# Reciprocal RMS by two DMAs through device memory from tile 2 on, and another final norm of the last tile

## What was changed

- For norms of tiles 2 to 15, without the last tile's norms 2 and 3 (54 norms per core), rstd goes from SBUF to a row of device memory by one DMA (128 partitions of 16 bytes), and a second DMA, which waits for the first, reads the row back into all 128 partitions (256 KB). The split, the transposition, the selection matmuls and both copies are left out there.
- For norms 1 to 3 of these, the sums' matmuls take every fourth token as their weights, so that a partition holds four tokens that are next to each other; norm 0 keeps its layout, and the row comes back permuted, which the one reader of it (line 1056) undoes with strided views.
- The last tile's norm 3 sums by matmuls with a 128 by 128 matrix of ones, so the sum stands on all partitions; ScalarE takes the root with the scale and epsilon, VectorE the reciprocal. Both halves' roots wait for the last Tanh, and all its final multiplications are on VectorE.

```diff
--- before.py
+++ after.py
@@ -449,6 +449,8 @@
     out_d = nc.dram_tensor("out", [NT, 128, 8, TT], F32, kind="ExternalOutput").ap()
     wb_d = nc.dram_tensor("wb", [len(UNITS), 128, 4096], BF16, kind="Internal").ap()
 
+    rs_d = nc.dram_tensor("rsd", [4 * NT, TT], F32, kind="Internal").ap()
+
     g = Graph()
     for name, n in KN_NSLOT.items():
         g.pool(name, n, ordered=name not in ("psum", "TG", "st", "rsB"))
@@ -475,7 +477,7 @@
         T["rel"] = sb("rel", [128, N["rel"], 512], F32)
         T["rsB"] = sb("rsB", [128, N["rsB"], 512], F32)
         T["scr"] = sb("scr", [128, N["scr"], 512], F32)
-        T["st"] = sb("st", [128, N["st"], 40], F32)
+        T["st"] = sb("st", [128, N["st"], 34], F32)
         T["hl"] = sb("hl", [128, N["hl"], 128], BF16)
         T["rT"] = sb("rT", [128, N["rT"], 128], BF16)
         T["Sbf"] = sb("Sbf", [128, N["Sbf"], 512], BF16)
@@ -483,7 +485,8 @@
         Sst = sb("Sst", [128, 512], F32)
         ident = sb("ident", [128, 128], BF16)
         sel = sb("sel", [128, 512], BF16)
-        ones = sb("ones", [128, 1], BF16)
+        ones = sb("ones", [128, 128], BF16)
+        epsc = sb("epsc", [128, 1], F32)
         cs = sb("cs_s", [128, C_W], F32)
         bB = sb("bB_s", [128, 512], F32)
         wsTb = sb("wsTb", [128, 512], BF16)
@@ -543,6 +546,7 @@
               [(sI, 1)], [c("sel")], V0)
         g.add({"pool": (0.3, lambda e: e.memset(NEGH[:, :], -0.5))}, [], [const("NEGH")], V0)
         g.add({"pool": (0.3, lambda e: e.memset(ones[:, :], 1.0))}, [], [const("ones")], V0)
+        g.add({"pool": (0.3, lambda e: e.memset(epsc[:, :], EPS))}, [], [const("epsc")], V0)
         g.add({"dve": (TINY, lambda e: e.tensor_scalar(out=csc(C_RET, 4), in0=csc(C_RET, 4), scalar1=0.5 * 128.0 ** 0.5, scalar2=None,
                                                       op0=ALU.mult))}, [c("cs")], [const("reth")], V0 + 1)
         cload("DTm", DTm[:, :], DTm_d[:, :], 14.0, 262144)
@@ -706,6 +710,7 @@
             nb = W // 128
             xreg = (lambda j: [(X[t][j], 0), (X[t][j], 1)]) if half is None else (lambda j: [(X[t][j], "h%d" % half)])
             p, st = g.buf("psum"), g.buf("st")
+            by_dma = t > 1 and half is None and not (t == NT - 1 and which > 1)
             acc = None
             for j in range(4):
                 s = g.buf("sq")
@@ -717,7 +722,7 @@
                         r = None
                         for k in range(2):
                             for b in range(nb):
-                                r = e.matmul(ps(p)[:, b:b + 1], ap(a)[:, k, b * 128:(b + 1) * 128], ones[:, :],
+                                r = e.matmul(ps(p)[:, b:b + 1], ap(a)[:, k, b * 128:(b + 1) * 128], ones[:, 0:1],
                                              start=(j == 0 and k == 0 and b == 0), stop=(j == 3 and k == 1 and b == nb - 1))
                         return r
                     g.add({"pe": (0.055 * 2 * nb, psums)}, [(s, 0), c("ones")], [(p, 0)], vt)
@@ -735,7 +740,10 @@
                 def sums(e, a=acc):
                     r = None
                     for b in range(nb):
-                        r = e.matmul(ps(p)[:, b:b + 1], ap(a)[:, 0, b * 128:(b + 1) * 128], ones[:, :], start=True, stop=True)
+                        col = ap(a)[:, 0, b * 128:(b + 1) * 128]
+                        if by_dma and which:
+                            col = ap(a)[:, 0, :].rearrange("p (n b) -> p b n", b=NB)[:, b, :]
+                        r = e.matmul(ps(p)[:, b:b + 1], col, ones[:, 0:1], start=True, stop=True)
                     return r
                 g.add({"pe": (0.065 * nb, sums)}, [(acc, 0), c("ones")], [(p, 0)], vt)
             g.add({"dve": (TINY, lambda e: e.tensor_scalar(out=stc(st, 0, nb), in0=ps(p)[:, 0:nb], scalar1=1.0 / D,
@@ -755,6 +763,14 @@
                 g.add({"dve": (TINY, lambda e: e.tensor_scalar(out=stc(st, 12, 4), in0=stc(st, 4, 4), scalar1=0.5,
                                                               scalar2=None, op0=ALU.mult))},
                       [(st, "rs")], [(st, "rh")], vt)
+            if by_dma:
+                rb, dr, row = g.buf("rsB"), g.buf(None), rs_d[4 * t + which]
+                g.add({"sp": (0.1, lambda e: e.dma_start(out=row.rearrange("(p b) -> p b", b=4), in_=stc(st, 4, 4)))},
+                      [(st, "rs")], [(dr, 0)], vt, dma=lambda: ("rw", st.slot), nbytes=2048, lat=4.0)
+                g.add({"sp": (0.1, lambda e: e.dma_start(
+                    out=ap(rb), in_=row.rearrange("(o n) -> o n", o=1).partition_broadcast(128).rearrange("a o n -> a (o n)")))},
+                    [(dr, 0)], [(rb, 0)], vt, dma=lambda: ("rb", rb.slot), nbytes=262144, lat=4.0)
+                return st, rb
             hl, rT = g.buf("hl"), g.buf("rT")
             if t < 2 and which == 0:
                 vt = 45.0 + t
@@ -787,6 +803,32 @@
             g.add({"act": (t_act(W), lambda e: e.activation(out=ap(rb)[:, 0:W], in_=ps(p)[:, 0:W], func=AF.Copy))},
                   [(p, 0), (p, 1)], [(rb, 0)], vt)
             return st, rb
+
+        def sum_last(t, vt, c0, W, reg):
+            p = g.buf("psum")
+            for j in range(4):
+                s = g.buf("sq")
+                g.add({"act": (t_act(2 * W), lambda e, s=s, j=j: e.activation(
+                    out=ap(s)[:, :, 0:W], in_=ap(X[t][j])[:, :, c0:c0 + W], func=AF.Square))},
+                      [(X[t][j], reg)], [(s, 0)], vt)
+
+                def bsum(e, s=s, j=j):
+                    r = None
+                    for k in range(2):
+                        r = e.matmul(ps(p)[:, 0:W], ones[:, :], ap(s)[:, k, 0:W], start=(j == 0 and k == 0),
+                                     stop=(j == 3 and k == 1))
+                    return r
+                g.add({"pe": (2 * W * MM / 512, bsum)}, [(s, 0), c("ones")], [(p, 0)], vt)
+            return p
+
+        def rstd_last(p, vt, W, after, ta):
+            rb = g.buf("rsB")
+            g.add({"act": (t_act(W) + ta, lambda e: e.activation(out=ap(rb)[:, 0:W], in_=ps(p)[:, 0:W], func=AF.Sqrt,
+                                                                scale=1.0 / D, bias=epsc[:, :]))},
+                  [(p, 0), c("epsc")] + after, [(rb, 0)], vt)
+            g.add({"dve": (0.17 + W / 960.0, lambda e: e.reciprocal(out=ap(rb)[:, 0:W], in_=ap(rb)[:, 0:W]))},
+                  [(rb, 0)], [(rb, 0)], vt, lock=("dve",))
+            return rb
 
         def cast(t, vt, on_dve=False):
             dst = g.buf("TG")
@@ -1053,7 +1095,13 @@
                 g.add(mmgroup(lambda p=p: ps(p), lambda kc, ks=ks: ap(u)[:, kc, ks],
                               lambda kc: ap(n1)[:, kc, :], 8), UB(u) + m.A1, [(p, 0)], vt.v)
                 ug = g.buf("scr")
-                g.add({"dve": (T512, lambda e, p=p, ug=ug: e.tensor_tensor(out=ap(ug), in0=ps(p), in1=ap(m.rb), op=ALU.mult))},
+                if m.t > 1:
+                    fu = lambda e, p=p, ug=ug: e.tensor_tensor(
+                        out=ap(ug).rearrange("q (b p) -> q b p", b=4), in0=ps(p).rearrange("q (b p) -> q b p", b=4),
+                        in1=ap(m.rb).rearrange("q (p b) -> q b p", b=4), op=ALU.mult)
+                else:
+                    fu = lambda e, p=p, ug=ug: e.tensor_tensor(out=ap(ug), in0=ps(p), in1=ap(m.rb), op=ALU.mult)
+                g.add({"dve": (T512, fu)},
                       [(p, 0), (m.rb, 0)], [(ug, 0)], vt.v)
                 g.add({"act": (t_act(512), lambda e, ug=ug: e.activation(out=ap(ug), in_=ap(ug), func=AF.Gelu_apprx_tanh))},
                       [(ug, 0)], [(ug, 0)], vt.v)
@@ -1230,7 +1278,8 @@
                         in1=ap(rb)[:, None, hs].to_broadcast([128, 2, 256]), op=ALU.mult))},
                         [(p, 0), (rb, 0)], [(gt, 0)], vt.v)
                     g.add({"act": (t_act(512), lambda e, gt=gt: e.activation(out=ap(gt), in_=ap(gt), func=AF.Tanh, scale=0.5))},
-                          [(gt, 0)], [(gt, 0)], vt.v)
+                          [(gt, 0)], [(gt, 0), (gt, "t")], vt.v)
+                    last = (gt, "t")
                     g.add({"pe": (2 * MM, pmm)}, [(pt, 0), c("wple0"), c("wple1")], [(p2, 0)], vt.v)
                     g.add({"dve": (T512, lambda e, p2=p2, gt=gt: e.scalar_tensor_tensor(
                         out=ap(gt), in0=ap(gt), scalar=1.0, in1=ps(p2), op0=ALU.add, op1=ALU.mult))},
@@ -1240,28 +1289,27 @@
                     fa = {"dve": (0.78, fad)} if (half, j) == (1, 3) else {"pool": (P512, fad)}
                     g.add(fa, [(gt, 0), (X[t][j], 0), (X[t][j], 1)], [(X[t][j], hk)], vt.v, lock=("pool", "dve"))
                     vt.adv(10 * MM)
-                fb = norm(t, 3, vt.v + (0 if half else 6), half)[1]
-                vf = vt.v + (0 if half else 30)
+                sums[half] = sum_last(t, vt.v + 2, 256 * half, 256, hk)
+                return last
+
+            def fin_half(half, after, vf):
+                hs = slice(half * 256, half * 256 + 256)
+                hk = "h%d" % half
```

(23 more changed lines are left out.)

## The program it belongs to

```python
def rmsnorm(x, g):
    y = x * rsqrt(mean(x * x, axis=-1, keepdims=True) + 1e-6)
    return y * g

h = rmsnorm(x, g_mix)                                # norm 0
q, k, v, g, u, sv = split(h @ w_in)                  # 1024 -> 3072
y_ret = silu(g) * layernorm(chunk_retention(rotary(q), rotary(k) * 128 ** -0.5, v)) * ret_norm_g
y_sg = spatial_gating(gelu(u), gelu(sv), w_s, b_s, sg_norm_g)
x = x + concat([y_ret, y_sg]) @ w_out
hf = rmsnorm(x, g_ffn) @ w_ff1                       # norm 1, 1024 -> 4096
x = x + square(relu(hf)) @ w_ff2
gate = sigmoid(rmsnorm(x, g_ple) @ w_ple_gate)       # norm 2
x = x + gate * (p @ w_ple)
return rmsnorm(x, g_final)                           # norm 3
```

## The kernel as it stood

| what | value |
|---|---|
| median of 3 runs | 3102.5 us (3099.65 to 3252.79) |
| the profiled execution's own time | 3104.02 us |
| its span (slowest of 8 cores) | 3102.4 us (cores 3093.1 to 3102.4) |
| granted TensorE clock, mean by core | 0.993 to 0.995 |
| TensorE busy | 3030.4 us, 98% |
| VectorE, ScalarE, GpSimd busy | 1874.8, 1191.5, 686.6 us (60%, 38%, 22%) |
| device memory traffic by DMA | 569.73 MB, mean 184 GB/s |

### Profiler output for the unedited kernel

How to read it: one execution, slowest core, us unless ns; L and a number is a source line. 1 busy time by engine, 2 the same in 40 slices (tenths; PEclk the granted TensorE clock), 3 DMA queues, 4 the chain that set the end, 5 groups by cost and what they waited for, 6 DMA issues and landing times.

```text
span 3102.4 us, 46572 instructions; the slowest of 8 cores (3093.1 to 3102.4 us)
## 1 busy us (share of the span) xinstructions
PE 3030.4 (98%) x15385; PEld 1439.7 (46%) x15689; DVE 1874.8 (60%) x3334; ACT 1191.5 (38%) x2052; POOL 686.6 (22%) x616
## 2 busy tenths in 40 slices
PE   6899999999999999999999999999999999999997
PEld 2444444444444444444444444444444444444444
DVE  6855657656566564665756656565565656656454
ACT  6643354433333434334334333333334333333322
POOL 4622122212031220313113031120312203121011
PEclk9999999999999999999999999999999999999999
DMA  9966676646657465474645657456474654745442
GB/s 249 295 215 209 192 224 197 211 148 169 207 150 217 142 186 199 142 216 159 196 161 169 211 150 217 150 166 214 151 210 146 177 195 154 218 141 185 161 166 81
DMA packets 160435, 569.73 MB, mean 184 GB/s; under 512 B 73916, under 2 KB 76092, under 8 KB 110024
## 3 DMA queue, kind: packets, MB, share of 16 engines
q1 hardware_dynamic: 160200, 566.73, 58.4%
HBM read 490.65 MB, written 60.82 MB: 178 GB/s over the span
## 4 chain that ended last, share of the span: by engine, by line
PE 93%; DMA 3%; DVE 1%; issue 1%; SPq 1%; POOL 0%; ACT 0%; DVEq 0%; ACTq 0%; POOLq 0%
PE ps L677 90%; DMA xb<-wf 2%; SPq L519 1%; PE ps L783 0%; PE ps L1215 0%; PE ps L1066 0%; PE ps L907 0%; PE ps L937 0%; PE ps L939 0%; PE ps L949 0%; DMA xb<-pT 0%; DMA out<-xb 0%; PE ps L738 0%; DVE scr L862 0%; POOL hT L1042 0%
## 5 line engine op out<-in xcount | busy, mean ns | idle before, releaser
L677 PE MATMUL ps<-TG,ring 128*128 128x512 bf16 x7444 | 1687.3, 380 | 14.1 <-DVE scr L862 2.2
L677 PEld LDWEIGHTS ps<-TG,ring 128*128 128x128 bf16 x7616 | 739.1, 98 | 876.9 <-issue 13.9
L677 PE MATMUL ps<-hT,ring 128*128 128x512 bf16 x3982 | 914.1, 379 | 5.3
L677 PEld LDWEIGHTS ps<-hT,ring 128*128 128x128 bf16 x4096 | 393.1, 98 | 451.9
L1097 DVE SCALAR_TENSOR_TENSOR rel<-ps,rsB 128x512 f32<-128x512 f32 x512 | 351.8, 690 | 318.7 <-PE ps L677 293.9
L1100 ACT ACTIVATE hT<-rel 128x512 bf16<-128x512 f32 x437 | 274.5, 629 | 675.6 <-DVE rel L1097 591.2
L677 PE MATMUL ps<-ring,TG 128*128 128x512 bf16 x1520 | 362.3, 381 | 5.8 <-DVE scr L862 3.3
L712 ACT ACTIVATE sq<-xb 128x1024 bf16<-128x1024 f32 (+1 forms) x260 | 269.4, 1037 | 168.9 <-POOL xb L1174 42.8
L1116 DVE TENSOR_TENSOR xb<-xb,ps 128x512 f32<-128x512 f32 x288 | 196.3, 683 | 191.3 <-PE ps L677 162.5
L1101 POOL TENSOR_TENSOR hT<-rel 128x512 bf16<-128x512 f32 x75 | 77.9, 1039 | 915.1 <-DVE rel L1097 902.1
L677 PEld LDWEIGHTS ps<-ring,TG 128*128 128x128 bf16 x1536 | 149.2, 98 | 180.5 <-issue 9.1
(11 more groups left out here) (131 smaller groups left out, 2201.0 us busy)
## 6 DMA issues: line engine op xcount, KB each, us to landing
ring<-wb SPq DMA_DIRECT2D x366, 1024.0 KB, 5.5
xb<-wf SPq DMA_DIRECT2D x100, 512.0 KB, 8.6
xb<-xT SPq DMA_DIRECT2D x64, 512.0 KB, 10.0
out<-xb SPq DMA_DIRECT2D x60, 512.0 KB, 9.5
wb<-ring SPq DMA_DIRECT2D x26, 1024.0 KB, 9.6
xb<-ROT SPq DMA_DIRECT2D x16, 512.0 KB, 10.1
xb<-pT SPq DMA_DIRECT2D x16, 512.0 KB, 10.3
TG<-wf SPq DMA_DIRECT2D x4, 512.0 KB, 14.9
```

Source lines behind the costliest of these rows:

```text
L677: r = e.matmul(out(), lhs(k), rhs(k), start=(start + k == 0), stop=(start + k == total - 1))
```

## Measured

The edit hardly moved the run time (-0.35%).

| | before | after |
|---|---|---|
| median | 3102.65 us | 3090.85 us |
| ratio | | 0.9965, 95% interval 0.9952 to 0.9978 |
| span of the profiled execution, mean of 8 cores | 3097.2 us | 3086.1 us |

What follows compares the result with a forecast made beforehand. TensorE was taken to bound the kernel: 3102.5 us, less 15 for matmuls leaving its stream, less 2 at the end, plus 1 for strided weights, gave about 3086 us, range 3073 to 3104.

Steps and rivals of the forecast that it cites:

- The mechanism: Long middle: TensorE bounds, busy 2286.93 of 2300 us; only work leaving its stream, or stalls entering it, change the time.
- matmul term: Long middle: transposing and four selection matmuls leave each of 54 norms, about 0.28 us a norm, 15 us in all.
- Strided weights: Sums' matmuls in the norms: strided weights may cost a little back, 0 to 3 us allowed, 1 in the sum.
- Stalls by the DMAs: Gates and other norms: queued DMAs or waits stall TensorE 3 us in 13 gates, 1 us elsewhere; some 75 us, about 3160.
- The end: Last tile, last square to final multiplications: the new final norm was to give a net gain of 2 us.
- The reciprocal: Last tile's final norm: costed only together with one square, two matmuls and root, perhaps 2.5 us in all.
- first half's multiplications: End: the other half's eight final multiplications, about 3.4 us, were to move behind the last Tanh.
- activation table load: End: the new final norm loads an activation table; a cost named without its own size.
- matmuls with ones: End: the last tile's sums by ones matmuls were to add about a microsecond.

## Review

### Why the prediction came out as it did

**The mechanism was right.** The prediction said that TensorE's stream bounds the kernel, that in the long middle only matmuls leaving the stream give time, and that the VectorE and ScalarE work removed is off the path. Measured: 0.35% faster (ratio 0.9965, interval 0.9952 to 0.9978), about 11 us, against 16.5 forecast. The main cause is that five small matmuls per norm, in 54 norms, left TensorE's stream. With five matmuls of the same shapes put back, and nothing else, the middle of the run (first to last column sums, mean of the cores) grew from 2769.2 to 2783.0 us, and the kernel was 0.17% slower than before the change. With the VectorE and ScalarE work put back instead, the middle was 2769.5 us. The 5 us that are missing lie mostly at the end (3.7 us) and in waits that entered the middle (2 us).

**Size of the matmul term.** Forecast 15 us, from 0.28 us per norm between the starts of the matmuls around them; measured 13.8 us, and 14.7 us (0.27 per norm) when TensorE's waits, 2.2 us after and 1.3 us with the matmuls put back, are taken off the middle. Reading what a small matmul costs from the starts of its neighbours, not from its duration of 0.22 us, was good to 3%. The forecast counted sixteen 512-column matmuls where the row lists fifteen; the weight loads of the same place show that it was sixteen:

```profile
2911.52 3.14 PEld L677 LDWEIGHTS ps<-hT,ring 128*128 128x128 bf16 x16
```

**Strided weights.** Forecast 0 to 3 us, 1 in the sum; measured, with TensorE's waits taken off, 1.4 us, 9 ns for each of 160 loads. With the sums' weights contiguous again the middle took 2766.9 us, 2.3 less, of which 0.9 us are shorter waits. In the changed kernel the median load of these matmuls takes 113 ns, with contiguous weights 96.

**Stalls by the DMAs (the way to a slower kernel).** The prediction's way to a slower kernel put some 75 us here (its own terms, 3 us in 13 gates and 1 us in 41 norms, add to 80), and its sum put nothing. Measured: TensorE's waits in the middle grew from 0.3 to 2.2 us, mean of the cores. Each of the two DMAs of a norm landed after 1.4 to 16.4 us, median 6.3, and no wait of TensorE between 400 and 3040 us is for one of them. Nine tenths of what it waited lie before 500 us; on the slowest core a wait of 2.5 us goes back to a load of x that landed after 13.5 us. The six kernels with the two DMAs have 1.3 to 2.6 us of such waits, the two without them 0.3 and 0.7, so they came with the DMA part of the change; that the two DMAs held up the load is likely and not shown. The reasons given why nothing worse would happen, that the mixer runs ahead and that eight PSUM banks cover some 14 us, fit this, but no run took the cover away; so that they are the reason is argued, not shown.

**The middle closes.** Matmuls -14.7, strided weights +1.4 and waits +2.0 are -11.3 us, as measured. Each is good to some tenths, so that the sum is exact is luck.

**The end: the step that failed.** The prediction put a net gain of 2 us there, and the end grew by 1.7 us (36.0 to 37.7 us from the last tile's first gate matmul to the end of the span): +0.6 us until the last Tanh starts, +0.3 from there to the last store's issue, +0.8 behind it. Two terms were off.

- The reciprocal was not costed. Square, two matmuls, root and reciprocal were taken as 2.5 us together; the reciprocal of 128 by 256 alone takes 1.75 us, and there are two, both on VectorE, which has the sixteen final multiplications to do as well. Without the two reciprocals the end took 33.9 us, 2.0 less than before the change: but for them, the gain of 2 us would have been there. The two halves' work on one engine adds up, so the second reciprocal waits for the first half's multiplications though its root is ready 3.5 us earlier. The Trainium skill says, in VectorE: DVE Perf Modes, section First, the fixed hardware budget, that the reciprocal is an iterative divide with a repeat count of 8. It gives no duration; the trace has 1.75 us, four times the 0.41 us of a multiplication of the same shape (3.25 us for eight).
- Final waits were put at nothing. Each DMA key (one per buffer slot) has its own semaphore, and the program ends with a wait on each. The change raised the final waits from 58 to 75, 50 ns each, and the tail behind the last store's issue from 3.9 to 4.75 us. With the last tile's norm changed alone the tail stayed at 3.9 us and the end was 36.8 us; with the two DMAs alone, the last tile's norm as before, the tail was 4.75 us or more and the end 37.3 us. The latter is 0.5 us more than the waits explain; 0.35 of it is a pause ahead of the last norm that the changed kernel doesn't have, and its cause is open.

Three smaller terms of the end went as said or cost nothing. The activation table load is there, 1.28 us, and the root followed directly behind it. The prediction put about a microsecond on the matmuls with ones: the last Tanh starts 0.6 us later, behind squares on ScalarE that waited 1.0 us for these matmuls, against 0.56 us for the column sums before. The first half's multiplications, which the prediction saw moving behind the last Tanh, stood behind it before the change too.

**What is left of the sum.** Middle -11.3, end +1.7, stretch between -0.2, and the start -1.3 us, in mean of the cores, make the -11.1 us of the mean span. The -1.3 of the start is not put down to the change: first sums come at 207.3 to 215.5 us on the cores of the kernel before alone. That the total still fell well inside the stated range owes something to the range: 3073 to 3104 us is wide beside errors of 4 and 2 us.

### To carry to other kernels

Where one engine is full for nine tenths of the run, cost a change by what it takes from that engine's stream, read from the starts of the neighbours of the removed instructions, and expect nothing from the rest; then check what the change does to the access pattern of the operands that stay in the stream. Cost the last microseconds as a separate program: there every operation counts, and an operation new to the kernel (here the reciprocal) needs a duration of its own before it is summed. Count what else the program does once per buffer or per DMA queue, such as the final waits. Cut the traces at marks common to both kernels, and take the bounding engine's waits off before a difference is put down to an edit: on these runs that resolved half a microsecond where the interval of the ratio was 8 us wide, and it turned 2.3 us for the strided weights into 1.4.

### What was not expected of the hardware

- A weight load of 128 by 128 bf16 with a stride of four elements (8 bytes) took 113 ns in the median, against 96 ns contiguous, and the stream paid for about half of that: 1.4 us over 160 loads, 9 ns each. The Trainium skill, in SBUF — State Buffer, section Door 1: The DMA port swizzle, states that SBUF is read at full bandwidth where at least two accesses fall into each 16-byte line, and that strides of up to 8 bf16 are free. Two of these accesses do fall into each line, and for these weight loads the measurement says otherwise.
- A semaphore wait that is already met took the issuing queue 50 ns, so the 75 at the end take some 4 us (4.1 from the first to the last, one of them 0.35), a part of it while the last store is still under way.
- A DMA that writes 2 KB and one that reads them back into 128 partitions, 54 times, queued among 366 loads of 1 MB: the loads' median to landing was 6.1 us against 5.5, and 6.1 to 6.6 in every kernel with these DMAs. A part of that is scatter: it was 5.9 with the last tile's norm changed alone. TensorE waited for none of these weight loads between 400 and 3040 us.
